# A block's first weighted values head by head, projections moved from its last step to the next, more accumulator banks in the fourth pair

**Profiler page.** The page is one execution under the profiler, slowest core; times in us unless marked ns, Lnnn a source line. Parts: engine busy times, 40 slices in busy tenths (PEclk is TensorE's granted clock), DMA queues, the critical chain, the costliest instruction groups (busy, mean ns, idle before and its releaser), DMA issues.

```text
span 1686.1 us, 33461 instructions; the slowest of 8 cores (1661.2 to 1686.1 us)
## 1 busy us (share of the span) xinstructions
PE 1449.0 (86%) x12048; PEld 758.3 (45%) x12048; DVE 985.1 (58%) x1333; ACT 906.4 (54%) x1438; POOL 92.0 (5%) x149
## 2 busy tenths in 40 slices
PE   1589999899877878999989988878899998999888
PEld 0244434355555334443435556433444343555653
DVE  3577352277776866634137677785683411567756
ACT  3454552267677545355237668654655422676754
POOL 0100131000000010002000000001001210000000
PEclk9999999899977998999989986899999999999889
DMA  6831824335576793173523468669334343354457
GB/s 164 144 109 48 146 76 99 79 68 122 131 165 194 253 193 115 38 145 81 122 41 78 114 137 220 190 248 201 113 96 88 81 106 78 76 119 96 112 164 262
DMA packets 213088, 215.37 MB, mean 128 GB/s; under 512 B 100288, under 2 KB 186304, under 8 KB 212160
## 3 DMA queue, kind: packets, MB, share of 16 engines
q1 hardware_dynamic: 174144, 173.61, 35.6%
q0 software_dynamic: 37488, 34.91, 14.4%
q10 hardware_dynamic: 1296, 4.72, 0.8%
HBM read 188.22 MB, written 44.04 MB: 138 GB/s over the span
## 4 chain that ended last, share of the span: by engine, by line
PE 63%; DVE 13%; DMA 7%; issue 7%; ACT 6%; SPq 3%; POOL 1%; DVEq 0%; ACTq 0%; POOLq 0%
PE psall L660 29%; PE psall L680 6%; PE psall L734 6%; PE psall L695 6%; DMA s_AR<-xw 3%; PE psall L719 3%; PE psall L654 2%; DMA y<-s_AR 2%; PE psall L875 2%; PE psall L841 2%; SPq L452 2%; DVE s_CH L1378 1%; DMA s_AR<-s_AR 1%; DVE s_AR L1431 1%; PE psall L852 1%
## 5 line engine op out<-in xcount | busy, mean ns | idle before, releaser
L660 PE MATMUL psall<-s_hT,s_wblk 128*128 128x512 bf16 (+1 forms) x2320 | 520.8, 374 | 12.1 <-DVE s_CH L1336 12.1
L1168 ACT ACTIVATE s_AR<-psall 128x1024 bf16<-128x1024 f32 (+1 forms) x288 | 273.1, 952 | 134.7 <-PE psall L778 59.9
L660 PEld LDWEIGHTS psall<-s_hT,s_wblk 128*128 128x128 bf16 x2320 | 206.0, 99 | 247.5 <-issue 26.8
L1394 DVE TENSOR_TENSOR s_AR<-s_AR,s_cb 128x1024 bf16<-128x1024 bf16 (+1 forms) x288 | 182.3, 643 | 90.6 <-ACT s_AR L1168 88.6
L1200 DVE SCALAR_TENSOR_TENSOR s_AR<-s_AR,s_small 128x1024 bf16<-128x1024 f32 x80 | 100.9, 1282 | 108.8 <-ACT s_small L1031 63.0
L734 PE MATMUL psall<-s_wblk,s_hT 128*128 128x512 bf16 x640 | 152.6, 387 | 0.0
L654 PE MATMUL psall<-s_cb,s_AR 128*128 128x128 bf16 x640 | 58.6, 252 | 94.1 <-DVE s_AR L1200 67.3
L1277 DVE CAST s_AR<-psall 128x512 bf16<-128x512 f32 x48 | 33.1, 690 | 149.1 <-PE psall L660 148.2
L1063 ACT ACTIVATE s_AR<-psall 128x512 bf16<-128x512 f32 x80 | 47.1, 595 | 118.6 <-PE psall L734 116.4
L680 PE MATMUL psall<-s_wblk,s_catA 128*128 128x512 bf16 x384 | 102.0, 389 | 9.7 <-DVE s_AR L1431 9.7
L680 PE MATMUL psall<-s_wblk,s_CH 128*128 128x512 bf16 x384 | 101.2, 387 | 0.0
(11 more groups left out here) (113 smaller groups left out, 2179.3 us busy)
## 6 DMA issues: line engine op xcount, KB each, us to landing
s_AR<-xw SPq DMA_DIRECT2D x119, 512.0 KB, 4.8
y<-s_AR SPq DMA_DIRECT2D x48, 512.0 KB, 3.7
s_AR<-vscr SPq DMA_DIRECT2D x60, 384.0 KB, 5.1
vscr<-s_AR SPq DMA_DIRECT2D x96, 192.0 KB, 2.2
s_AR<-vscr SPq DMA_DIRECT2D x24, 480.0 KB, 7.1
s_AR<-s_AR SPq DMA_DIRECT2D x192, 32.5 KB, 1.9
s_catA<-wpw POOLq DMA_DIRECT2D x12, 512.0 KB, 10.7
s_wblk<-wkq POOLq DMA_DIRECT2D x12, 512.0 KB, 6.6
```

What stands on the lines that cost most here:

```text
L660: ins = e.matmul(ps, lhsT=w[:, kc, c0:c0 + 128], rhs=cols(kc), start=(kc == 0), stop=(kc == 7))
L1168: e.activation(out=P[N % 3][:, 0:2 * w].rearrange("p (h n) -> p h n", h=2), in_=PSALL[:, b0:b0 + 1024].rearrange("p (h n) -> p h n", h=2)[ ...
L1394: e.tensor_tensor(out=pt, in0=pt, in1=mask.unsqueeze(1).to_broadcast([128, n, w]), op=ALU.mult).then_inc(sem["dve_mask"], 1)
```

**Starting point.**

- time, median of 3 (lowest to highest): 1682.24 us (1681.28 to 1685.36)
- the profiled execution's own time: 1687.71 us
- its span on the slowest core (all cores): 1686.1 us (1661.2 to 1686.1)
- PE / DVE / ACT busy, share of the span: 86% / 58% / 54%
- granted PE clock, mean of the slowest core: 0.941

**Computes.**

```python
DILATED_PATTERNS = ((128, 1), (512, 4), (2048, 16))
def dilated_mixture_attention(q, k, v):
    parts = [dilated_window_partial(q, k, v, w, d) for (w, d) in DILATED_PATTERNS]
    m_all = jnp.max(jnp.stack([p[1] for p in parts], axis=0), axis=0)
    num = sum(p[0] * jnp.exp(p[1] - m_all)[..., None] for p in parts)
    den = sum(p[2] * jnp.exp(p[1] - m_all) for p in parts)
    return (num / den[..., None]).astype(q.dtype)
...
h = rms_norm(x, norm_pre)
z = h @ w_in
q, k, v, g_attn, c_a, c_b, g_conv = jnp.split(z, ...)
attn = dilated_mixture_attention(q, k, v).reshape(B, S, D_ATTN) * jax.nn.silu(g_attn)
conv = conformer_conv(c_a, c_b, ...) * jax.nn.silu(g_conv)
y = jnp.concatenate([attn, conv], axis=-1) @ w_out
return x + rms_norm(y, norm_post)
```

**Change tried.** Four edits. The fill projections of steps 1, 7, 13 and 19 of a pair (where PE also ends a block) are done one step later, ahead of the next block's first weighted values. That first far step goes head by head, and each head waits only for its own bank's readers. In the fourth pair the accumulators rotate over banks 4 to 6 (4 to 7 in the last job). In the c1 stage DVE copies out two transposed tiles one unit earlier.

```diff
@@ fill_plan
+    for n in range(1, NSTEP, 6):
+        plan[n], plan[n + 1] = [], plan[n] + plan[n + 1]
@@
-        def acc_bank(gb, h):
-            return 4 + h
+        def acc_bank(job, gb, h):
+            if gb < 12:
+                return 4 + h
+            return 4 + (2 * gb + h) % (4 if job + 1 == NJOB else 3)
+
+        def bank_before(job, gb, h):
+
+            for before in range(2 * gb + h - 1, -1, -1):
+                if acc_bank(job, before // 2, before % 2) == acc_bank(job, gb, h):
+                    return divmod(before, 2)
+            return None
@@ tensor_program
+            def bank_free(job, gb, h):
+
+                if gb >= 12 and acc_bank(job, gb, h) >= 6:
+                    kq_copied(e, job, 3, len(kq_chunks(job)) - 2)
+                    kq_copied(e, job, 3, len(kq_chunks(job)) - 1)
+                before = bank_before(job, gb, h)
+                if before is not None:
+                    e.wait_ge(sem["dve_num"], m.at("dve_num", (job,) + before))
+                    e.wait_ge(sem["act_inv"], m.at("act_inv", ("ln", job) + before))
...
-                rest(first, r == 0)
-                rest(first + 2, False).then_inc(sem["pe_rest"], 1)
-                m.put("pe_rest", key)
-                for a in range(4):
-                    c0 = 192 * (a // 2) + 64 * (a % 2)
-                    for h in range(2):
+                def whole(h):
+                    for a in range(4):
+                        c0 = 192 * (a // 2) + 64 * (a % 2)
                         e.matmul(out[h][:, r, a, :], lhsT=VF[rp][:, half, a, 192 * r + 64 * h:192 * r + 64 * h + 128],
                                  rhs=p[:, h, c0:c0 + 64], start=False, stop=False, skip_group_check=True)
-                e.wait_ge(sem["pe_rest"], m.at("pe_rest", key))
-                rest(last, False)
-                return rest(last + 2, False)
+
+                for h in range(2):
+                    if r == 0:
+                        bank_free(job, gb, h)
+                    rest(h, first, r == 0).then_inc(sem["pe_rest"], 1)
+                    m.put("pe_rest", key + (h,))
+                    if h == 0:
+                        whole(0)
+                e.wait_ge(sem["pe_rest"], m.at("pe_rest", key + (0,)))
+                rest(0, last, False)
+                whole(1)
+                e.wait_ge(sem["pe_rest"], m.at("pe_rest", key + (1,)))
+                return rest(1, last, False)
@@ weighted_values
-                if j == 0:
-                    if gb > 0:
-                        e.wait_ge(sem["dve_num"], m.at("dve_num", (job, gb - 1, 1)))
-                        e.wait_ge(sem["act_inv"], m.at("act_inv", ("ln", job, gb - 1, 1)))
@@ vector_program, c1 stage
-                    n = pair_at(job, un, 3)
+                    n = pair_at(job, un, 2)
                     if n is not None:
                         for j in range(n, n + 2):
                             evict_rows(job, j)
```

More of the change, by code:

```diff
@@ L841, in rest, with far_weighted @@
+            def far_weighted(job, gb, key, rp, r, half, p, out):
+                first, last = (0, 1) if r == 0 else (1, 0)
+                def rest(h, which, start):
+                    for a in (which, which + 2):
+                        c0, rows = 192 * (a // 2) + 128, slice(64 * (a % 2), 64 * (a % 2) + 64)
+                        v = VF[rp][:, 1 - half, a] if a % 2 == half else VX[rp][:, a // 2]
                         ins = e.matmul(out[h][:, r, a, :], lhsT=v[rows, 192 * r + 64 * h:192 * r + 64 * h + 128], rhs=p[rows, h, c0:c0 + 64],
-                                       start=start, stop=False, skip_group_check=True)
+                                       start=(start and a == which), stop=False, skip_group_check=True)
@@ L843, in rest @@
                     return ins
-                first, last = (0, 1) if r == 0 else (1, 0)
-                rest(first, r == 0)
-                rest(first + 2, False).then_inc(sem["pe_rest"], 1)
-                m.put("pe_rest", key)
-                for a in range(4):
-                    c0 = 192 * (a // 2) + 64 * (a % 2)
-                    for h in range(2):
+                def whole(h):
+                    for a in range(4):
+                        c0 = 192 * (a // 2) + 64 * (a % 2)
                         e.matmul(out[h][:, r, a, :], lhsT=VF[rp][:, half, a, 192 * r + 64 * h:192 * r + 64 * h + 128],
@@ L890, in weighted_values @@
                 e.wait_ge(sem["dve_mask"], m.at("dve_mask", (job, N)))
-                if j == 0:
-                    if gb > 0:
-                        e.wait_ge(sem["dve_num"], m.at("dve_num", (job, gb - 1, 1)))
-                        e.wait_ge(sem["act_inv"], m.at("act_inv", ("ln", job, gb - 1, 1)))
-                out = [PB[acc_bank(gb, h)].rearrange("p (r a n) -> p r a n", r=2, a=4) for h in range(2)]
+                out = [PB[acc_bank(job, gb, h)].rearrange("p (r a n) -> p r a n", r=2, a=4) for h in range(2)]
                 p = P[N % 3][:, 0:768 if j < 2 else 1024].rearrange("p (h n) -> p h n", h=2)
                 if j < 2:
-                    ins = far_weighted((job, N), rp, j, half, p, out)
+                    ins = far_weighted(job, gb, (job, N), rp, j, half, p, out)
                 elif j < 4:
@@ L1081, in log_sums @@
                     e.wait_ge(sem["pe_pv"], m.at("pe_pv", (job, hp, 6 * b + 5, h)))
-                    e.activation(out=r[64 * h:64 * h + 64, :], in_=PB[acc_bank(gb, h)][64 - 64 * h:128 - 64 * h, :], func=AF.Ln).then_inc(sem["act_inv"], 1)
+                    e.activation(out=r[64 * h:64 * h + 64, :], in_=PB[acc_bank(job, gb, h)][64 - 64 * h:128 - 64 * h, :], func=AF.Ln).then_inc(sem["act_inv"], 1)
                     m.put("act_inv", ("ln", job, gb, h))
@@ L1261, in numerators @@
                     e.wait_ge(sem["pe_pv"], m.at("pe_pv", (job, gb // 4, 6 * (gb % 4) + 5, h)))
-                    e.tensor_tensor(out=to[rows], in0=PB[acc_bank(gb, h)].rearrange("p (r a n) -> p r a n", r=2, a=4)[rows], in1=gate[rows],
+                    e.tensor_tensor(out=to[rows], in0=PB[acc_bank(job, gb, h)].rearrange("p (r a n) -> p r a n", r=2, a=4)[rows], in1=gate[rows],
                                     op=ALU.mult).then_inc(sem["dve_num"], 1)
```

**Outcome.** New time over old: 0.9961, so close to no change.

The changed kernel takes 1678.43 us (median), the kernel before on the same chip 1682.38 us; the ratio is 0.9961, with a 95% interval of 0.9946 to 0.9977. That is 6.6 us (1682.38 times 0.0039), where 22 were forecast.

What follows compares the result with a forecast made beforehand. PE was taken to bound the first three pairs, step-to-step latency the fourth. Terms of 15, 8 and 2 us made 25, less about 3 gave a 22 us gain: 1660 us, range 1645 to 1676.

Steps and rivals of the forecast that it cites:

- 15 in pairs one to three: Pairs one to three of attention: 15 us counted of the 18.2 us PE waits for its accumulators at block starts.
- 8 in the fourth pairs: Fourth pairs of attention: extra banks remove accumulator waits, but ACT and DVE work remains; 8 us counted of 21.7.
- 2 in the c1 stages: c1 stages: earlier copies let DVE work while ACT computes row sums; 2 us counted of PE's 14.8 us wait for DVE.
- less 3 for losses: Whole kernel: about 3 us taken off the 25 us sum for clock and for waits that reappear at the masks.
- The matmuls stay the same in number and shape: Matmuls on PE: the change leaves their number and shape as before; no time was put on this.
- In the first three PE is the bound, so idle time taken away shortens the span directly: Attention's first three pairs: PE sets the pace, busy 43.84 of 48 us in job one's second pair; 15 us counted.
- The feared path to 1690 us: DVE's doubled copies and normalisations make PE wait more than it gains, masks and clock hurt; about 1690 us, slower 0.04.

**Why the prediction was wrong.**

The forecast was 1660 us, a gain of 22 (15 in pairs one to three, 8 in the fourth pairs, 2 in the c1 stages, less 3 for losses). Measured: 1678.43 us against 1682.38, a ratio of 0.9961, 6.6 us. By stages (each from its first ScalarE instruction to that of the next, mean of the eight cores of one execution): 6.5 us gained in pairs one to three, 4.5 lost in the fourth pairs, 7.2 gained in c1. So the gain that was measured came from the part that was given 2 us, and the attention parts, which were to give 23, gave 2.0 together.

**The main cause: what the c1 stages gained (7.2 us) is about the whole gain, since attention's gain was mostly spent again.** It went on switches between products on 64 and on 128 rows (14.5 us of PE's busy time, of which undoing them gave 2.2 to 4.5 us back), and on two loads of the last job that came in the wrong order (7.0 us). With the copies alone in the kernel before, the c1 stages took 299.2 us in place of 308.4 and the mean span fell by 9.2 us (ratio 0.9972, 0.9946 to 0.9998); with everything but the copies the ratio was 0.9978 (0.9949 to 1.0006). The timed ratios alone do not rank the two. The stages do, and so do the spans averaged over cores and over all executions, each against the kernel before beside it: 7.1 us less with the copies alone (1668.3 against 1675.4), 1.3 less with everything but them (1678.2 against 1679.5).

**"The matmuls stay the same in number and shape", so the head-by-head order was counted as free.** This step failed. PE's waits for the accumulators in pairs one to three did fall by 16.3 us (19.3 to 3.0), where 15 were forecast. But each far step's 16 products took 0.81 us in place of 0.65, since PE switches between products on 64 rows and on 128 four times in place of twice; a switch takes 0.12 to 0.13 us from start to start, where two products of one kind are 0.03 us apart. Over the 72 far steps of pairs one to three that is 11.5 us. PE's busy time there rose by 14.5 us in all (394.4 to 408.9); the waits for masks fell by 5.0 as well, and 6.5 us were left. With both heads together again the far step took 0.66 us and PE's busy time was back at 393.3. With both heads together and successive products on one bank the far step took 0.66 us too, which shows that the switches cost, and not the bank. On such switches the Trainium skill, "TensorEngine Tiling (Array Packing)", section "Key Properties", says that changing the tiling mode drains TensorE; the trace agrees, with 0.16 us for two further switches at a granted clock of 1.

**The extra PE time is not lost one for one.** Undoing the order took 15.6 us off PE's busy time, and the nine stretches of pairs one to three got only 2.2 us shorter (4.5 with one bank at a time), because 6.0 us of accumulator waits and 6.3 us of mask waits came back. Single executions of the same order differed by up to 3 us in these stretches, so 2.2 and 4.5 are not told apart. So even in the best of these orders the shift of the projections and the rest gave 8.7 to 11.1 us of the 15. The prediction's step "In the first three PE is the bound, so idle time taken away shortens the span directly" holds in part: behind PE's waits for the accumulators stands the chain of exponential and mask.

**The fourth pairs: 8 us forecast, 4.5 lost.** In jobs one and two the accumulator waits fell by 6.9 us (15.7 to 8.8) and the stretches shortened by only 1.0 us. In the last job the stretch grew from 42.1 to 47.6 us. There, the change moved two DMA issues past each other: after it the 1024 KB of output weights were issued ahead of the 480 KB of mid values on seven of eight cores, and the latter landed after 12.9 to 17.5 us in place of mostly 5 to 6. PE waited 8.7 us for them on the slowest core. With the weight load two steps later they landed in 4.8 to 6.6 us and the stretch took 40.6 us. This loss, 7.0 us (47.6 less 40.6), was in no term of the sum, though the trace of before had it on two cores (waits of 4.8 and 3.9 us). On such a collision the Trainium skill, "DMA: Bandwidth & Descriptors", section "Queues, rings and completion order", says that each DMA engine takes turns between the queue rows it has work for, packet by packet. By that rule the two loads share the engines while both are under way; the trace agrees in that both got longer: the 480 KB took 12.9 to 17.5 us in place of 4.8 to 6.5, and the 1024 KB 14.5 to 18.3 in place of 12.8 to 14.0. With the extra banks taken away again, beside the late weights, the three stretches got 3.6 us longer: the direction was right, the 8 too large. That ScalarE and VectorE, which do the same work in each step, held the rest is likely and not tested.

**The c1 stages: 2 us forecast, 7.2 measured.** The mechanism was right, the term mis-sized, as it was read from the wrong wait. It was priced by PE's wait for DVE's products (14.8 us), which did not fall: it grew, to 18.5 us. What the edit takes away is the transposes' wait for the copies that free their PSUM bank, 26.8 us over the span of the slowest core, a row of the same view that the sum did not use. In the c1 stages it went from 16.4 us to nothing, mean of the cores; 6.5 of that came back in the wait for products (14.8 to 21.3) and 2.6 in the transposes' wait for normalised rows (1.1 to 3.7). With the copies put back one unit later the wait was 16.3 again. The feared path to 1690 us, two copies and two normalisations in one unit of DVE, came in part: the wait for products did grow, but by less than the wait for the copies fell.

What is not settled: which of the attention edits moves the two loads of the last job past each other. Undoing the head-by-head order, or the early copies, left the weights ahead on seven or all of the eight cores. With the early copies alone they were ahead on one core, by 0.1 us. And with two banks alone in the fourth pair the mid values' load was still 0.7 us late (13.8 us after the pair's first exponential, where it was 13.1 before). That leaves the shift of the projections for its lateness, which was not run alone. Also open is a wait of 6.1 us on one core of the kernel with the late weights: its records point to a late load of instructions, but no run tests that.

**What to carry to other kernels.**

Splitting a run of products so that each half waits only for its own buffer can cost more than it saves, if it also breaks up groups of products on the same number of rows (here the nine stretches took 422.5 us with the split and 418.1 without, means of four and two kernels): compare the time from first to last start of the group. Price an edit by the wait whose releaser it moves, and list every wait ahead of the instructions it frees. And where two large loads are issued from different queues within half a microsecond, a change of phase can swap them. Fix their order by a wait, so that the small load that is needed first goes first; here that took the last job's fourth pair from 47.6 to 40.6 us.

**What the runs showed of the hardware.**

- At a granted clock of 1, 16 products of 64 columns took 0.65 us with two switches between 64 and 128 rows and 0.81 us with four; which of two banks the next product writes made no difference (0.66 us each). From start to start two products of one kind on the same rows were 0.03 us apart, and 0.12 to 0.13 us at a switch; products on 64 rows that alternate between the lower and the upper half started in pairs 0.007 us apart.
- A load of 480 KB on SyncE's queue took 4.7 to 6.6 us when a load of 1024 KB from GpSimd was issued 1.5 us or more behind it (16 loads), and 12.7 to 17.9 us when it was issued 0.3 to 2.1 us ahead (25 loads, over five kernels). When the 1024 KB followed by 0.2 to 0.5 us, the 480 KB took 4.8 to 8.6 us on thirteen cores and 12.6 on one; when they were ahead by less than 0.3 us, it took 6.0 to 15.7 us.
- In thirteen waits of PE of 1.3 to 6.1 us that no semaphore or data load accounts for, over eight traces, a 16 KB load on the queue of instruction loads began 2.3 to 2.7 us before PE went on.
